# Narrow products set between wide ones, low parts by VectorE alone, gates and head scores moved, in a two-layer decoder trunk

## The chip, the cores and the metric

The kernel runs on one core of one Trainium2 chip. The metric is the device time of one execution in microseconds (us). One execution was also recorded by the hardware profiler; all rows of the profile come from it.

## The reference

A decoder trunk of two layers for 256 tokens of width 1024, with 256 memory tokens. Layer 0 begins with one combined input projection. Its columns feed a gated DeltaNet mixer (4 heads of 128) and a dilated attention mixer (8 heads of 64):

```python
qkv, z, beta_in, a_in, qkv_d = jnp.split(x @ w_in, [...], axis=-1)
qkv = jax.nn.silu(causal_dwconv(qkv, conv_w))          # 4 taps
q = l2norm(q) * DN_HEAD_DIM ** -0.5 ; k = l2norm(k)    # sums of squares per head
beta = jax.nn.sigmoid(beta_in)                         # gates
g = -jnp.exp(a_log) * jax.nn.softplus(a_in + dt_bias)  # decay, then its cumsum
```

The DeltaNet part solves a triangular system per head, which the kernel does by seven levels of block inversion. The dilated attention takes a softmax of masked scores for each of its 8 heads. Layer 1 begins with a short gated convolution instead. Each layer then attends into the memory tokens and applies a mixture of 16 experts, of which two of one group are chosen for each token. Every sublayer ends with a layer norm of the scaled input plus its result.

## The kernel before, in words

**Steps.** The work is a list of steps, each a tuple such as ("qkv", 1, 0), made by trunk_steps (L81). TAKES (L175) and the function takes (L190) say which engines have a part in a step. Each engine walks the same list in order and does its own part of each step that it takes: TensorE (PE), ScalarE (ACT), VectorE (DVE), GpSimd (POOL). Each engine counts its finished steps on a semaphore, and at(engine, step) is the count that another engine waits for. So a part that waits holds up every later part on its engine. In particular, VectorE and ScalarE begin their part of a step that TensorE takes only when TensorE's part is counted.

**Banks.** Results of TensorE go to the 8 banks of PSUM in the order of the steps; a step waits until the step eight before it has been emptied.

**Split products.** Most projections are computed from float32 operands cut in two: a high part (rounded, made by ScalarE) and a low part (the rest, made by VectorE). A product of 256 columns has 48 passes of 128x256: for each of two halves and each of 8 slices k, high by low, high by high, low by high (by_feature_split L1780, by_token_split L1792). The parts of the weights are made in a step ("w_split", s). The function with_weight_splits (L68) puts it right ahead of an earlier product: for most, right ahead of the product before s, with whatever stands there in the list. ScalarE writes the high parts to two buffers in turn, so it also waits until TensorE has finished the product two before. For the qkv products GpSimd makes the second half of the low part (L834 to L840), and VectorE only the first (L1606 to L1611).

**The first stretch.** ("qkv", s, m) is the projection for a quarter of q, k and v (s is 0, 1, 2): ScalarE evicts it, VectorE adds three taps of the convolution for each of two channels (L1439), and ("silu", s, m) is ScalarE's activation. The first of them, ("qkv", 0, 0), is not split; its passes are in ("qkv_first",) and ("qkv_second",). ("qd", m), ("vd", m) and ("kd", m) are the projections for the dilated attention. ("levels", i) are masks made by VectorE.

**Narrow products.** ("ba",) is 16 float32 products with 8 columns each, two passes a product (L2039 to L2044); VectorE copies the result and adds the bias. ("gates",) has two exponentials and a logarithm on ScalarE, each with a table load of its own, then VectorE's part. ("cumsum",) is one small product. ("sumsq",) is squares on GpSimd, 16 products with one column each (L2067 to L2074) and a logarithm on ScalarE; ("cols",) takes exponentials of it.

**Levels.** After the projections come ("rowg", t) to ("inv0", t), t being one of two halves of the tokens. Then, for k from 1 to 6, blk (GpSimd), inv_v, inv_u and inv_x. Between inv_v and inv_u stand pieces of the dilated attention, in the list heads: d_scores, d_probs, d_pT, d_pv, and the transposes of the memory tokens, memT. The tokens are loaded once ("kd", 1) is done (L700).

**Routing.** At the end of the cross-attention of each layer, ("route", l, t) multiplies by the router (16 products of 16 columns in passes). In layer 1 the steps ("warm", 0) and ("warm", 1) are products whose result nothing reads.

Of the kernel before, what the change touches and what calls it, by code (L numbers as in the profile page):

```python
# [42 lines left out]
P = 128  # L43
# [37 lines left out]
def trunk_steps():  # L81
# [28 lines left out]
    def projected_normed(l, s, *between):  # L110
# [4 lines left out]
        def hT(t):  # L115
# [10 lines left out]
          ("ba",), ("silu", 1, 0), ("gates",), ("qkv", 2, 0), ("silu", 1, 1), ("qkv", 2, 1), ("cumsum",), ("silu", 2, 0), ("qd", 0),  # L126
          ("silu", 2, 1), ("levels", 0), ("sumsq",), ("cols",), ("qd", 1), ("levels", 1), ("vd", 0), ("levels", 2),
# [6 lines left out]
    heads = [[("d_scores", 0)],  # L134
             [("d_probs", 0), ("d_scores", 1)] + memT[0:2],
# [19 lines left out]
    a += projected_normed(0, 1, ("xk", 1, 0)) + [("route", 0, 1), ("gain_scale", 0), ("route_soft", 0), ("xk", 1, 1),  # L155
# [34 lines left out]
def takes(step):  # L190
    if step[0] == "w_split" and step[1][0] == "qkv":
        return (ACT, DVE, POOL)
    if step[0] in ("xT", "memT", "hT"):
        return (PE, ACT) if step[-1] == 0 else (PE, DVE)
    if step == ("qkv", 0, 0):
        return (ACT, DVE)
    return TAKES[step[0]]
# [6 lines left out]
def trunk_kernel(nc, x, mem, ab_w_in, ab_conv_w, ab_a_log, ab_dt_bias, ab_norm_w, ab_w_out, sc_w_in, sc_conv_w,  # L204
# [111 lines left out]
    with ExitStack() as ctx:  # L316
# [462 lines left out]
        def _(pool):  # L779
# [11 lines left out]
            for step in steps:  # L791
# [42 lines left out]
                elif kind == "w_split":  # L834

                    pool.wait_ge(*at(ACT, step))
                    n, w, low = split_cols(step[1])
                    k = slice(KD // 2, KD)
                    done(nc.gpsimd.tensor_tensor(low[:, k, :], w[:, k, :],  # L839
                                                 w_high[split_no[step[1]] % 2][:, k, :].bitcast(F32), ALU.subtract))  # L840
# [337 lines left out]
        def _(dve):  # L1178
# [176 lines left out]
            for n, seg in enumerate(segments):  # L1355
                if n:
                    experts(n - 1)
                for step in seg:
# [247 lines left out]
                    elif kind == "w_split":  # L1606
# [3 lines left out]
                        k = slice(0, KD // 2 if POOL in takes(step) else KD)  # L1610
                        done(V.tensor_tensor(low[:, k, :], w[:, k, :], w_high[i % 2][:, k, :].bitcast(F32), ALU.subtract))  # L1611
# [119 lines left out]
        def _(pe):  # L1731
# [37 lines left out]
            def split_parts(step):  # L1769
# [8 lines left out]
                return w_high[split_no[step] % 2], split_cols(step)[2]  # L1778

# [223 lines left out]
            for n, seg in enumerate(segments):  # L2003
                if n:
                    experts(n - 1)
                for step in seg:
# [23 lines left out]
                    elif kind == "warm":  # L2030

                        for k in range((2, 4)[step[1]]):
# [6 lines left out]
                    elif kind == "ba":  # L2039
                        pe.wait_ge(wba_in, 16)  # L2040
                        for t in range(NT):
                            ins = chain(b[:, t * 2 * NH:(t + 1) * 2 * NH],
                                        [(hT[:, k, t * P:(t + 1) * P], wba[:, k, :]) for k in range(KD)])
                        done(ins)  # L2044
# [16 lines left out]
                    elif kind in ("qd", "kd"):  # L2061
                        by_feature_split(step)
                    elif kind == "vd":
# [223 lines left out]
```

## Time and profile before

| | us |
|---|---|
| median of 3 runs | 1025.56 (1025.44 to 1026.41) |
| profiled execution | 1025.98 |
| its span | 1024.1 |
| TensorE matmul busy | 961.9 (94%) |
| VectorE busy | 440.0 (43%) |
| ScalarE busy | 266.2 (26%) |
| GpSimd busy | 48.6 (5%) |
| DMA | 281.00 MB, mean 274 GB/s |

The span runs from the first to the last instruction; times in rows count from its start. Matmuls overlap in the pipeline, so TensorE's busy time is not its peak rate. A float32 product appears as two passes, a pass being one weight load and one matmul. "L1746" is the line of a helper that many steps share, so stretches of time are read and not the line alone.

### The profile page before, as it was taken

The page shows a single profiled execution, that of the slowest core. Times are in us where ns is not written, and L with a number is a line of the kernel's source. Part 1 is how long each engine was busy: PE and PEld are TensorE (multiplying, and loading weights), DVE is VectorE, ACT ScalarE, POOL GpSimd, SP SyncE. Part 2 cuts the span into 40 slices and gives each one's busy share as a digit, 9 for nine tenths or more (in the row PEclk, how much of TensorE's full clock was granted, in tenths as well). Part 3 has the DMA queues.
Part 4 walks back from the last instruction along what each step waited for, and adds up shares of the span by engine and source line. Part 5 has one row for each costly group of instructions (what it writes and reads, how often), then busy time and mean ns, then how long its engine had stood idle before and what let it go on. Part 6 is the DMA issues. An engine that isn't in the chain of part 4 may idle for free.

```text
span 1024.1 us, 13486 instructions
## 1 busy us (share of the span) xinstructions
PE 961.9 (94%) x5436; PEld 636.8 (62%) x5436; DVE 440.0 (43%) x777; ACT 266.2 (26%) x415; POOL 48.6 (5%) x56
## 2 busy tenths in 40 slices
PE   6899899999999899999998999999999899999994
PEld 6899896489975734343433799769955443434332
DVE  4665665445444433222221665655345332322216
ACT  3553437323421311111110433223312111111100
POOL 3230320000000000000000000000000000000000
PEclk9989999999999999999999999999998999999997
DMA  9935300544429299999999974408349699999991
GB/s 344 337 110 168 121 1 1 205 165 164 164 85 405 110 384 425 423 423 427 422 424 411 389 262 169 164 1 318 135 187 388 243 404 426 421 427 423 424 422 50
DMA packets 67496, 281.00 MB, mean 274 GB/s; under 512 B 6092, under 2 KB 6516, under 8 KB 42868
## 3 DMA queue, kind: packets, MB, share of 16 engines
q1 hardware_dynamic: 65200, 273.88, 67.5%
q10 hardware_dynamic: 2244, 6.38, 1.6%
q8 instruction: 38, 0.62, 0.2%
q14 instruction: 14, 0.11, 0.0%
HBM read 279.20 MB, written 1.05 MB: 274 GB/s over the span
## 4 chain that ended last, share of the span: by engine, by line
PE 84%; DVE 5%; ACT 4%; DMA 3%; issue 2%; POOL 1%; SPq 0%; DVEq 0%; ACTq 0%; POOLq 0%
PE ps L1746 41%; PE ps L1845 20%; PE ps L1854 11%; PE ps L1752 4%; PE ps L2191 2%; PE ps L1757 2%; DMA ring<-in_moe_w_down 2%; PE ps L2178 2%; DMA ring<-in_ab_w_in 1%; ACT split L1127 1%; DVE ring_low L1611 1%; ACT arena L901 1%; POOL ring_low L839 1%; PE ps L2033 1%; PE ps L2072 0%
## 5 line engine op out<-in xcount | busy, mean ns | idle before, releaser
L1746 PE MATMUL ps<-split 128*128 128x256 f32 x1312 | 240.4, 286 | 6.8 <-POOL ring_low L839 4.5
L1746 PEld LDWEIGHTS ps<-split 128*128 128x128 f32 x1312 | 205.2, 192 | 8.8 <-issue 5.6
L1845 PE MATMUL ps<-ring,hT 128*64 128x512 f32 x640 | 169.4, 595 | 0.0
L1746 PE MATMUL ps<-split,ring_low 128*128 128x256 f32 x496 | 141.3, 285 | 0.0
L1854 PE MATMUL ps<-ring,arena 128*64 128x512 f32 x512 | 114.1, 596 | 12.5 <-ACT arena L901 8.7
L1845 PE MATMUL ps<-arena,hT 128*64 128x512 f32 x384 | 113.3, 597 | 4.4 <-issue 4.4
L1611 DVE TENSOR_TENSOR ring_low<-ring,split 128x2048 fp32r<-128x2048 f32 (+1 forms) x41 | 92.2, 2254 | 56.6 <-ACT split L1127 56.6
L1274 DVE TENSOR_TENSOR arena<-arena,ps 128x512 f32<-128x512 f32 x16 | 17.3, 1080 | 192.8 <-PE ps L1845 192.8
L1845 PEld LDWEIGHTS ps<-ring,hT 128*64 128x64 f32 x640 | 56.2, 138 | 70.3 <-issue 70.1
L1746 PEld LDWEIGHTS ps<-split,ring_low 128*128 128x128 f32 x496 | 95.7, 193 | 0.0
L1127 ACT ACTIVATE split<-ring 128x2048 fp32r<-128x2048 f32 x41 | 77.9, 1908 | 58.6 <-PE ps L1746 53.2
L1854 PEld LDWEIGHTS ps<-ring,arena 128*64 128x64 f32 x512 | 36.7, 137 | 78.5 <-issue 70.6
L1845 PEld LDWEIGHTS ps<-arena,hT 128*64 128x64 f32 x384 | 36.6, 138 | 77.6 <-issue 77.6
L1228 DVE SCALAR_TENSOR_TENSOR outp_parts<-ps,arena,outp_parts 128x512 fp32r<-128x512 f32 x32 | 24.0, 751 | 94.7 <-ACT outp_parts L909 94.7
L1746 PE MATMUL ps<-ring,arena 128*128 128x512 f32 x128 | 56.0, 593 | 0.8 <-DVE arena L1723 0.8
L909 ACT ACTIVATE outp_parts<-ps,arena 128x512 fp32r<-128x512 f32 x32 | 22.0, 687 | 111.9 <-PE ps L1854 111.9
L1752 PE MATMUL ps<-arena 128*128 128x128 f32 x360 | 45.0, 283 | 4.1 <-POOL arena L848 2.1
L854 POOL TENSOR_TENSOR arena<-arena,nexp 128x1 f32<-128x1 f32 x12 | 6.8, 571 | 864.1 <-DVE arena L1568 864.1
L1752 PEld LDWEIGHTS ps<-arena 128*128 128x128 f32 x360 | 42.9, 198 | 5.8 <-DVE arena L1486 2.3
L1746 PE MATMUL ps<-ring_low,split 128*128 128x256 f32 x160 | 45.6, 285 | 0.0
L1746 PEld LDWEIGHTS ps<-ring,arena 128*128 128x128 f32 x128 | 24.0, 190 | 29.7 <-issue 28.7
L1253 DVE TENSOR_TENSOR h<-h,ps 128x512 f32<-128x512 f32 x64 | 39.9, 676 | 3.6 <-PE ps L1746 3.6
(272 smaller groups left out, 1109.4 us busy)
## 6 DMA issues: line engine op xcount, KB each, us to landing
ring<-in_moe_w_down SPq DMA_DIRECT2D x64, 1024.0 KB, 13.2
ring<-in_moe_w_up SPq DMA_DIRECT2D x48, 1024.0 KB, 15.0
ring<-in_moe_w_gate SPq DMA_DIRECT2D x32, 1024.0 KB, 10.9
arena<-in_moe_w_gate SPq DMA_DIRECT2D x32, 1024.0 KB, 16.1
ring<-in_xa_w_kv SPq DMA_DIRECT2D x8, 2048.0 KB, 8.1
arena<-in_moe_w_up SPq DMA_DIRECT2D x16, 1024.0 KB, 19.5
ring<-in_ab_w_in SPq DMA_DIRECT2D x6, 2048.0 KB, 16.2
ring<-in_sc_w_in SPq DMA_DIRECT2D x6, 2048.0 KB, 21.7
```

What stands on the lines that cost most here:

```text
L909: nc.scalar.activation(outp_high[:, half * BANK:(half + 1) * BANK], ps[:, O_BANK + half, :], ACTF.Copy, scale=gslot).then_inc(high_out, 1)
L1127: done(nc.scalar.activation(w_high[i % 2], w, ACTF.Copy))
L1228: return V.scalar_tensor_tensor(outp_low[:, c], ps[:, O_BANK + half, :], gslot, outp_high[:, c].bitcast(F32), ALU.mult, ALU.subtract)
L1253: V.tensor_tensor(hv, hv, ps[:, Y_BANK + i, :], ALU.add).then_inc(added, 1)
L1611: done(V.tensor_tensor(low[:, k, :], w[:, k, :], w_high[i % 2][:, k, :].bitcast(F32), ALU.subtract))
L1746: ins = M(dst, a, b, start=i == 0, stop=i == len(pairs) - 1)
L1752: ins = M(dst[:, hd * P:(hd + 1) * P], stationary(hd), moving(hd), start=True, stop=True)
L1757: ins = nc.tensor.transpose(dst[:, i * P:(i + 1) * P], src, ident[:])
L1845: ins = M(b[r, :], xgT[:, k, o + j * SLOTS:o + (j + 1) * SLOTS], w[j][:, k, :], start=k == 0, stop=k == KD - 1)
L1854: ins = M(b[r, :], hidT[:, k, r], slot_of(l, 2, j)[:, k, half * BANK:(half + 1) * BANK], start=k == 0, stop=k == 3)
L2178: ins = M(b, src[:, k, t * P:(t + 1) * P], w[:, k, :], start=k == early(s)[0], stop=False)
L2191: ins = M(b, src[:, k, t * P:(t + 1) * P], w[:, k, :], start=False, stop=k == late[-1])
```

## The change

Five edits. The low part of the qkv weights is made by VectorE alone. The products of ("ba",) are issued within ("qkv", 2, 1) and those of ("sumsq",) within ("vd", 0), one after the first of each three wide passes; the steps ("ba",) and ("sumsq",) of TensorE keep only their waits, and are counted when their last product is issued. The steps ba, gates, cumsum, sumsq and cols move in the list. ("d_scores", 0) and the first two memT steps move ahead of the first level. A step ("warm", 2) with one product is put ahead of ("route", 0, 1).

```diff
-          ("ba",), ("silu", 1, 0), ("gates",), ("qkv", 2, 0), ("silu", 1, 1), ("qkv", 2, 1), ("cumsum",), ("silu", 2, 0), ("qd", 0),
-          ("silu", 2, 1), ("levels", 0), ("sumsq",), ("cols",), ("qd", 1), ("levels", 1), ("vd", 0), ("levels", 2),
+          ("silu", 1, 0), ("qkv", 2, 0), ("silu", 1, 1), ("ba",), ("qkv", 2, 1), ("silu", 2, 0), ("qd", 0),
+          ("silu", 2, 1), ("levels", 0), ("gates",), ("qd", 1), ("levels", 1), ("cumsum",), ("sumsq",), ("vd", 0), ("cols",), ("levels", 2),
           ("vd", 1), ("levels", 3), ("kd", 0), ("kd", 1)]
...
-    heads = [[("d_scores", 0)],
-             [("d_probs", 0), ("d_scores", 1)] + memT[0:2],
+    a += [("d_scores", 0)] + memT[0:2]
+    heads = [[],
+             [("d_probs", 0), ("d_scores", 1)],
...
-    a += projected_normed(0, 1, ("xk", 1, 0)) + [("route", 0, 1), ("gain_scale", 0), ...
+    a += projected_normed(0, 1, ("xk", 1, 0)) + [("warm", 2), ("route", 0, 1), ("gain_scale", 0), ...
...
-    if step[0] == "w_split" and step[1][0] == "qkv":
-        return (ACT, DVE, POOL)
...
-                        k = slice(0, KD // 2 if POOL in takes(step) else KD)
-                        done(V.tensor_tensor(low[:, k, :], w[:, k, :], w_high[i % 2][:, k, :].bitcast(F32), ALU.subtract))
+                        done(V.tensor_tensor(low, w, w_high[i % 2].bitcast(F32), ALU.subtract))
...
+            def ba_product(j):
+                t, k = divmod(j, KD)
+                b = ps[:, bank_of[("ba",)], :]
+                return M(b[:, t * 2 * NH:(t + 1) * 2 * NH], hT[:, k, t * P:(t + 1) * P], wba[:, k, :],
+                         start=k == 0, stop=k == KD - 1)
+            def sumsq_product(j):
+                t, i = divmod(j, 8)
+                return M(ps[:, bank_of[("sumsq",)], j:j + 1], sq[:, i, t * P:(t + 1) * P], ones[:, 0:1], start=True, stop=True)
+            def by_feature_beside(step, product):
+                high, low = split_parts(step)
+                b = ps[:, bank_of[step], :]
+                for i in range(2):
+                    c = slice(i * P, (i + 1) * P)
+                    for k in range(KD):
+                        at_i = b[:, i * T:(i + 1) * T]
+                        M(at_i, high[:, k, c], x_low[:, k, :], start=k == 0, stop=False)
+                        if i * KD + k < 2 * KD - 1:
+                            product(i * KD + k)
+                        else:
+                            done(product(2 * KD - 1))
+                        M(at_i, high[:, k, c], x_high[:, k, :], start=False, stop=False)
+                        ins = M(at_i, low[:, k, c], x_high[:, k, :], start=False, stop=k == KD - 1)
+                done(ins)
...
-                        for k in range((2, 4)[step[1]]):
+                        for k in range((2, 4, 1)[step[1]]):
...
+                    elif step == ("qkv", 2, 1):
+                        by_feature_beside(step, ba_product)
...
+                    elif step == ("vd", 0):
+                        by_token_beside(step, sumsq_product)
```

by_token_beside does for ("vd", 0) what by_feature_beside does for ("qkv", 2, 1). Also gone are GpSimd's part of w_split and the loops that issued the narrow products in their own steps.

## Rows read from the trace of the kernel before

**Rows 1.** The page: the chain by engine, and the granted clock in 40 slices.
```profile
PE 84%; DVE 5%; ACT 4%; DMA 3%; issue 2%; POOL 1%; SPq 0%; DVEq 0%; ACTq 0%; POOLq 0%
...
PEclk9989999999999999999999999999998999999997
```

**Rows 2.** Waits up to 180 us: who waited for whom, us in total, times, longest.
```profile
PE ps L1746 <- POOL ring_low L839: 4.5, 2, 2.9
```

**Rows 3.** Windows: us; busy (x) of PE, PEld, DVE, ACT, POOL; granted clock; DMA share, GB/s.
```profile
36.00:40.00 4.00, 4.00 (x35) 4.00 (x35) 3.18 (x2) 0.00 (x0) 2.10 (x1) 1.00 1.05 390
41.50:44.00 2.50, 2.50 (x24) 2.50 (x24) 1.61 (x4) 2.48 (x4) 0.00 (x0) 1.00 1.05 387
44.60:47.60 3.00, 3.00 (x15) 3.00 (x16) 1.13 (x5) 1.70 (x5) 0.00 (x0) 0.50 1.03 384
68.40:69.00 0.60, 0.60 (x4) 0.60 (x5) 0.00 (x0) 0.00 (x0) 0.00 (x0) 0.50 0.00 0
69.50:74.50 5.00, 5.00 (x24) 5.00 (x25) 1.83 (x6) 3.70 (x6) 0.00 (x0) 0.50 0.00 0
...
109.40:112.70 3.30, 0.81 (x6) 0.42 (x4) 2.88 (x5) 2.35 (x10) 1.97 (x3) 0.98 0.31 109
112.90:115.90 3.00, 3.00 (x14) 3.00 (x15) 0.00 (x0) 0.60 (x1) 1.83 (x2) 0.50 0.00 0
...
32.30:35.10 2.80, 0.00 (x0) 0.00 (x0) 1.88 (x5) 2.80 (x4) 2.51 (x1) 1.00 1.03 389
```

**Rows 4.** The chain up to 180 us: start, length, what.
```profile
20.58 5.96 PE ps L1746 x48
...
53.53 5.95 PE ps L1746 x48
```

**Rows 5.** Timeline of VectorE: start, us, engine line op out<-in xcount [idle before <-releaser].
```profile
19.26 4.54 DVE L1611 TENSOR_TENSOR ring_low<-ring,split 128x1024 fp32r<-128x1024 f32 x2
...
31.37 1.23 DVE L1611 TENSOR_TENSOR ring_low<-ring,split 128x1024 fp32r<-128x1024 f32 x1 [0.61 <-ACT split L1127]
...
42.28 3.07 DVE L1439 SCALAR_TENSOR_TENSOR arena<-ps,par,arena 128x255 f32<-128x255 f32 x6 [3.10 <-ACT arena L995]
...
45.66 0.17 DVE L1416 SCALAR_TENSOR_TENSOR arena<-arena 128x8 f32<-128x8 f32 x1
...
63.70 2.28 DVE L1611 TENSOR_TENSOR ring_low<-ring,split 128x2048 fp32r<-128x2048 f32 x1
```

**Rows 6.** Timeline of ScalarE: gates, sumsq, and a high part of the weights.
```profile
46.29 1.28 ACT L983 ACT_TABLE_LOAD   x1
47.58 0.30 ACT L983 ACTIVATE arena<-arena,ones 128x8 f32<-128x8 f32 x1
...
69.44 0.27 ACT L1003 ACTIVATE arena<-ps,small 128x16 f32<-128x16 f32 x1 [1.57 <-PE ps L2072]
...
83.53 1.92 ACT L1127 ACTIVATE split<-ring 128x2048 fp32r<-128x2048 f32 x1 [3.33 <-PE ps L1746]
```

**Rows 7.** Timeline of GpSimd: its half of a low part.
```profile
31.41 3.40 POOL L839 TENSOR_TENSOR ring_low<-ring,split 128x1024 fp32r<-128x1024 f32 x1 [8.69 <-ACT split L1127]
```

**Rows 8.** Timeline of TensorE around the first two levels.
```profile
112.79 3.54 PE L1752 MATMUL ps<-arena 128*128 128x128 f32 x16 [2.09 <-POOL arena L848]
...
122.83 1.04 PE L1757 MATMUL ps<-ident,arena 128*128 128x128 f32 x8
...
127.60 0.57 PE L1752 MATMUL ps<-arena 128*128 128x128 f32 x3 [0.15 <-DVE arena L1493]
```

**Rows 9.** Timeline of TensorE around the routing of layer 0.
```profile
329.93 7.15 PE L1746 MATMUL ps<-memT,ring 128*128 128x256 f32 x32
...
339.51 1.99 PE L1746 MATMUL ps<-wr,hT 128*128 128x16 f32 x16 [1.55 <-DVE hT L1408]
341.34 8.78 PE L1746 MATMUL ps<-memT,ring 128*128 128x256 f32 x32
349.96 0.30 PE L2258 MATMUL ps<-arena,below 128*128 128x32 f32 x2
```

More of the change, by code:

```diff
@@ L153, in trunk_steps @@
     a += y[:1] + x_split("mem", 0) + y[1:] + ln[:6] + kv[:-1] + ln[6:] + kv[-1:] + x_split("xq", 0) + cross(0)
-    a += projected_normed(0, 1, ("xk", 1, 0)) + [("route", 0, 1), ("gain_scale", 0), ("route_soft", 0), ("xk", 1, 1),
+    a += projected_normed(0, 1, ("xk", 1, 0)) + [("warm", 2), ("route", 0, 1), ("gain_scale", 0), ("route_soft", 0), ("xk", 1, 1),
                                                  ("route_top", 0), ("weights", 0), ("place", 0)]
@@ L833, in _ @@
                     done(ins)
[L834 to L840, printed above, removed]
                 elif kind == "blk":
@@ L1778, in split_parts, with by_token_beside @@
                 return w_high[split_no[step] % 2], split_cols(step)[2]
+            def ba_product(j):
[21 more added lines that the diff above has]
+                done(ins)
+            def by_token_beside(step, product):
+                high, low = split_parts(step)
+                b = ps[:, bank_of[step], :]
+                for t in range(NT):
+                    c = slice(t * P, (t + 1) * P)
+                    for k in range(KD):
+                        at_t = b[:, t * T:(t + 1) * T]
+                        M(at_t, x_high[:, k, c], low[:, k, :], start=k == 0, stop=False)
+                        if t * KD + k < 2 * KD - 1:
+                            product(t * KD + k)
+                        else:
+                            done(product(2 * KD - 1))
+                        M(at_t, x_high[:, k, c], high[:, k, :], start=False, stop=False)
+                        ins = M(at_t, x_low[:, k, c], high[:, k, :], start=False, stop=k == KD - 1)
+                done(ins)
             def by_feature_split(step):
@@ L2040, in _ @@
                         pe.wait_ge(wba_in, 16)
[L2041 to L2044, printed above, removed]
+                    elif step == ("qkv", 2, 1):
+                        by_feature_beside(step, ba_product)
                     elif kind == "qkv":
@@ L2069, in _ @@
                         pe.wait_ge(*at(POOL, step))
-                        for t in range(NT):
-                            for i in range(8):
-                                ins = M(b[:, 8 * t + i:8 * t + i + 1], sq[:, i, t * P:(t + 1) * P], ones[:, 0:1],
-                                        start=True, stop=True)
-                        done(ins)
                     elif kind == "cumsum":
```

## The prediction

> **What bounds the kernel now.** The page was read first: TensorE carries 84% of the chain that ended last, and the granted clock is below full in a few slices [rows 1]. So a microsecond of TensorE waiting, or at the half clock, is a microsecond of the kernel, and the rest of the reading is confined to the places that the diff touches. The waits of TensorE up to 180 us come next: two waits for GpSimd's low parts, 4.5 us together [rows 2]. The windows then give the price of a product: a wide pass (256 columns) takes 4.00/35 to 4.00/34, 0.117 us; a narrow one (8 columns) 2.50/24 to 2.50/22, 0.112 us, although it streams a thirtieth of the columns; weight loads are busy throughout in both, so loading sets both. At the half clock a pass takes 3.00/14, 0.213 us, of either kind [rows 3]. The clock falls after some 3 us of narrow passes and after the thin stretch at 109 to 113 us; it stayed at 1.00 over the empty 2.8 us at 32.3 [rows 3]. The timelines of VectorE, ScalarE and GpSimd were read last, for what stands in each queue [rows 5 to 7].
>
> A product of 48 wide passes takes 48 x 0.119 = 5.7 us back to back, 5.96 with the latency of the last one [rows 4]. In what follows a row's start plus its length is its end.
>
> **The change part by part.** I walk through the products in order, since each part moves what is queued behind it. "High" is ScalarE's w_split (1.9 us [rows 6]), "low" VectorE's.
>
> *Low parts by VectorE alone.* A whole low part is 2.28 us on VectorE; half of one is 1.23, while GpSimd's half beside it took 3.40 [rows 5, 7]. At the start this costs: TensorE began ("qkv",0,1) at 20.58 [rows 4], when VectorE's first half, begun at 19.26 [rows 5], was in; the whole comes 2.28 - 1.23 = 1.05 later, so 21.6. The high part for ("qkv",1,1) hangs on the end of that product, so VectorE's part of it starts 1.05 later than 31.37 [rows 5], at 32.4, and ends at 34.7; TensorE follows at 34.85. Before it was GpSimd's end, 31.41 + 3.40 = 34.81 [rows 7], plus a hand-over of 0.35 (the five waits of the product are looked at in turn), 35.17. The net of this first exchange is only -0.3. Afterwards ("qkv",2,0) follows without a wait at 40.6, as ("ba",) no longer stands in front.
>
> *("qkv",2,1).* Gates and their two table loads are gone from ScalarE here (1.28 each, ended by the function at 47.58 [rows 6]). VectorE now sets the start: the taps of ("qkv",1,1) began 7.1 after its product, 35.17 to 42.28, and take 3.07 [rows 5]; so from 41.95 to 45.0, then the low part until 47.3. TensorE starts at 47.4 instead of 53.53 [rows 4], 6.1 earlier.
>
> *Narrow passes between wide ones.* 16 products of two passes are 32 x 0.112 = 3.6 us wherever they stand, as loading is already the bound of the wide stream. I take 3.6 (bounds: nothing, if the loads vanished behind the wide streams; 32 x 0.213 = 6.8 at the half clock). So ("qkv",2,1) with ba's products lasts 9.3, until 56.7. What goes is the clock loss of narrow-only stretches: about 3.1 us of wide passes at half after ba (0.50 at 44.6 to 47.6), 1 - 0.117/0.213 = 45% of it, 1.4; after sumsq over 6 us (0.50 at 68.4 and still at 74.5), 2.8 [rows 3].
>
> *What now waits behind ("ba",).* The step is queued on VectorE ahead of the low part of ("qd",0), because the function with_weight_splits inserts that low part right before ("qkv",2,1). VectorE waits for the sixteenth narrow product, which ends with the wide ones, then does ba (some 0.5, from the end of the taps 45.35 to 45.83 [rows 5]), then 2.28. TensorE starts ("qd",0) at 59.7: 3.0 of waiting, and all of the 6.1 is spent (before, the product ahead ended at 59.48 [rows 4]).
>
> *Gates behind the last activation.* ("qd",1) follows at 65.4 and ends at 71.1. ScalarE evicts ("qd",0) and does the last silu until 66.8 (an estimate: two functions of 512 columns, where one of 2048 takes 1.92 [rows 6], and the hand-over), then gates: two table loads of 1.28, three small functions and one of 0.30 [rows 6], 3.3, until 70.0; only then high for ("vd",0) until 71.8, low until 74.1. TensorE starts ("vd",0) at 74.2, 3.1 of waiting, and with sumsq's products takes 9.3: until 83.5, where it also ended before (83.53 [rows 6]). So nothing is left of the earlier starts.
>
> *What waits behind ("sumsq",).* ScalarE's part of sumsq is queued ahead of the high part of ("vd",1), inserted right before ("vd",0). It waits for the last narrow product, at the very end of ("vd",0). Then Ln 0.27, high 1.9, low 2.3 [rows 5, 6], about 4.5 with the hand-overs (bounds 4.2 and 5.2, with gates' table or one more load of 1.28 in part), with nothing for TensorE to do. Before, both parts were made during ("vd",0). So ("vd",1) starts at 88.0 instead of 83.4: **+4.5**. ("kd",0) and ("kd",1) keep their distances: VectorE's next low parts come within some tenths of their products; it holds 0.5 us of small work more there.
>
> *The clock behind that wait.* 4.5 us empty is longer than the thin stretch of 3.3 us (0.81 busy) after which the clock fell at 112.7, and ("inv_v",1) ran its passes at 0.213 [rows 3, 8]. A stretch of some 3.3 us at half costs 1.5 us; bounds 0 and 3.1 (the longer one, as after sumsq). I take **+1.5**.
>
> The Trainium skill, "TensorE: Matmul & The Clock Gate", section "HAM oscillation — how this bites in real kernels", says that bursts parted by waits each start again with a throttled array; by that rule the two waits of about 3 us would cost 1.5 each as well, +3 on the sum; the trace agrees only in part, as the clock stayed up over 2.8 empty us.
>
> *Head scores ahead of the first level.* TensorE waits 2.09 us there for GpSimd [rows 8]. The two memT steps (8 passes, 1.04 with the last latency, 0.9 of TensorE's time) and the scores of head 0 (two passes of 128 and two of 256 columns, as much as six of memT's, 0.65) go into it. That the memory tokens have come by then is taken from the old order, where the same steps began without a wait 11 us later [rows 8]; were they late, up to 1.5 of the gain is lost. The scores leave the path from between ("inv_v",1) and ("inv_u",1). With 1.5 us more work in the thin stretch the clock should hold: 3.54 becomes 1.8 [rows 8], less 0.4 for GpSimd's second block, which keeps its time (an estimate between 0 and 0.65). 0.65 + 1.75 - 0.4 = 2.0. At level 2 the memT passes go, 0.9, but VectorE, behind the probabilities of head 0, is next: it ended the wait at 127.60 [rows 8], and is relieved only of a copy of 512 columns, which I put at 0.6. **-2.6** (bounds -1.5 without the clock, -3.2).
>
> *("warm",2).* One 128x512 product (4 times a pass of 256 columns, 7.15/32 = 0.22 [rows 9]: 0.9 us) in the 1.55 us that TensorE waits before ("route",0,1) [rows 9]. The following ("xk",1,1) took 8.78 against 7.15 for its like, and TensorE went on from it to ("place",0) without waiting [rows 9]. **-1.6** if the clock holds, 0 if not; were there no wait, it would cost 0.9.
>
> Sum: 4.5 + 1.5 - 2.6 - 1.6 = **+1.8**. The experts behind start when TensorE comes to them, and the transfers with them, so it carries through. The profiled execution took 1025.98, its span is 1024.1; 1025.98 + 1.8 = 1027.8. The median, 1025.56, lies 0.4 below that execution, so the forecast in terms of the median is **1027.4**.
>
> **The rivals.**
> (A) *The array stays slow through ("vd",0).* The wait of 3.1 us before ("vd",0) may drop the clock, being nearly as long as the thin stretch of 3.3 [rows 3]. What comes next is not wide work but the mixture, 80 passes; after sumsq, where narrow passes still ran at the half clock ahead of the wide ones, it stayed at half from 68.4 to 74.5 at least [rows 3]. If it doesn't return in the mixture, 80 x (0.213 - 0.115) = 7.8 are added: 1035.2. For it: the wait follows directly. Against: the clock held at 32.3 over nearly as much.
> (B) *Narrow passes hide.* If a narrow product's loads were drawn behind the wide streams, each mixture would shrink from 9.3 towards 5.7, and as the end of each sets the waits behind it, all of it counts: 2 x -3.6 if both loads of a product hide (1020.2), half if one of the two does (1023.8); I put it between, 1022.0, faster. Against: the loads are busy all of the time in the wide stretch (4.00 of 4.00 [rows 3]). It decides from a narrow pass of under 0.07 us. The Trainium skill's same page, section "Step-by-step: what each phase is for", says that a load is pulled ahead of running matmuls, so that it passes beside them; by that alone this would be the outcome; in the wide stretch of the trace the loads are already back to back.
> (C) *No clock losses at all*: as the forecast without the 1.5, 1025.9, no change.
> (D) *The first wait drops the clock too*, ("qd",0) runs partly at half: +1.5, 1028.9.
>
> **How the numbers follow.** Forecast 0.36, A 0.27, B 0.09, C 0.13, D 0.15. No change is within 0.2%, 1023.5 to 1027.6, which is about what can be told. The forecast has its own range, 1025 to 1030, as its bounds on clock and warm move it by 1.5 each; it lies on the edge, so half of it, all of A and nearly all of D are slower: 0.57. C and the other half are no change: 0.32. B and tails of C: 0.11 faster. The range reaches to A and not to B: 1023.3 to 1036.0.
>
> **What would show it.** In the waits of the new kernel: TensorE waiting for VectorE's ring_low three times before ("qd",0), ("vd",0), ("vd",1), of 2.9, 3.1 and 4.5 us, and no wait for GpSimd's. Product starts at 21.6, 47.4, 59.7, 74.2 and 88.0. Windows inside the mixtures at 1.00 with 0.115 us a pass, or at 0.50 in ("vd",0) for A. ("inv_v",1) at 1.8 us, the wait ahead of it near 0.6. ("xk",1,1) near 7.1. The forecast is wrong if ("vd",1) starts without a long wait, or if the mixtures last under 8.5 us.

## The result and the profile after

The changed kernel took 1039.01 us, the median of four executions (1034.53 to 1040.12), against 1025.92 of the kernel before, executed beside it: a ratio of 1.0116 with a 95% interval of 1.0082 to 1.0149. It is slower by 13.1 us, where +1.8 was forecast, and lies outside the range given (1023.3 to 1036.0). Its profiled execution took 1038.4, with a span of 1036.5, 12.4 longer than the span before.

The chain of waits of the kernel after, from 19 us to the first level (start, length, what; the products are L1737, the second mixture L1813). It answers to [rows 4]:

```profile
19.44 11.68 PE ps L1737 x96
32.78 11.68 PE ps L1737 x96
...
55.21 2.22 DVE ring_low L1602
57.63 8.34 PE ps L1737 x48
...
67.12 1.28 ACT L972
...
70.44 1.81 ACT split L1119
72.27 2.30 DVE ring_low L1602
...
75.40 0.22 PE ps L1813
...
77.43 0.42 PE ps L1813
...
90.44 1.91 ACT split L1119
92.37 2.30 DVE ring_low L1602
94.87 20.02 PE ps L1737 x144
```

Three stretches without TensorE are on it (ba's copy and a low part behind the mixture; gates' table loads, high and low; high and low behind sumsq). The prediction had all three. What it didn't have is the doubling from 0.22 to 0.42 at L1813, inside ("vd", 0), and ("qd", 0) taking 8.34 for 48 passes, where a product of 48 took 5.95 before [rows 4].

The waits of TensorE after, up to 180 us (what waits, what ended it, total, times, longest), against [rows 2]:

```profile
PE ps L1737 <- DVE ring_low L1602: 6.7, 2, 4.0
...
PE ps L1808 <- DVE ring_low L1602: 3.1, 1, 3.1
PE ps L1737 <- ACT split L1119: 2.7, 1, 2.7
```

No wait for GpSimd's ring_low is left. In its place stand 2.7 before ("qd", 0) and 4.0 before ("vd", 1) in the first row, and 3.1 before ("vd", 0). The last row is the wait ahead of the first split product, which was there before too (1.67 then).

The windows after (stretch; length; busy time and number of TensorE's matmuls and weight loads, of VectorE, ScalarE, GpSimd; granted clock as a share of 2.4 GHz; DMA), against [rows 3]:

```profile
45.60:54.60 9.00, 9.00 (x79) 9.00 (x80) 2.89 (x6) 2.23 (x2) 4.03 (x4) 1.00 0.85 313
54.70:57.60 2.90, 0.23 (x2) 0.03 (x1) 2.83 (x5) 2.63 (x4) 0.00 (x0) 0.75 0.47 120
57.70:63.00 5.30, 5.30 (x25) 5.30 (x26) 5.09 (x9) 0.61 (x1) 0.00 (x0) 0.50 0.86 326
63.10:71.40 8.30, 8.30 (x72) 8.30 (x72) 2.16 (x11) 5.35 (x9) 0.00 (x0) 1.00 0.01 2
71.60:74.90 3.30, 0.19 (x3) 0.10 (x2) 2.60 (x3) 1.12 (x2) 0.00 (x0) 1.00 0.64 155
75.00:76.60 1.60, 1.60 (x14) 1.60 (x15) 0.98 (x5) 0.00 (x0) 0.00 (x0) 1.00 1.05 410
76.80:90.30 13.50, 13.50 (x65) 13.50 (x65) 0.00 (x0) 0.04 (x1) 0.00 (x0) 0.50 0.16 61
90.60:94.80 4.20, 0.26 (x2) 0.00 (x0) 2.43 (x2) 4.17 (x6) 0.00 (x0) 0.50 0.00 0
94.90:100.50 5.60, 5.60 (x26) 5.60 (x27) 5.04 (x12) 0.96 (x1) 0.00 (x0) 0.50 0.00 0
100.80:114.80 14.00, 14.00 (x119) 13.89 (x118) 5.26 (x8) 3.10 (x3) 0.00 (x0) 1.00 0.43 151
```

The first mixture runs at full clock, 9.00/79 = 0.114 us a pass, as forecast. The clock falls in the first wait (0.75 over that window) and is back at 63.0. It holds over the second wait, falls at 76.7, two microseconds into the second mixture, and stays at half (1.2 GHz of 2.4) through that mixture, the third wait and the first 5.7 us of the next three products, until 100.6. Passes run at half for 5.3 + 13.5 + 5.6 = 24.4 us; at 45% each ([rows 3]: 0.117 against 0.213), 11.0 us are lost, where the forecast had 1.5. The 9.5 between them are most of the miss of 11.3.

Behind the projections the loss stops. The starts of GpSimd's blocks in the levels (the last row is that of the third level), kernel before and then after:

```profile
107.61 2.32 POOL L848 TENSOR_TENSOR arena<-arena,levels 128x512 f32<-128x512 f32 x2 [46.51 <-DVE arena L1472]
...
128.86 2.29 POOL L848 TENSOR_TENSOR arena<-arena,levels 128x512 f32<-128x512 f32 x2 [5.00 <-PE ps L1752]
```

```profile
121.81 2.32 POOL L840 TENSOR_TENSOR arena<-arena,levels 128x512 f32<-128x512 f32 x2 [71.67 <-DVE arena L1464]
...
140.61 2.27 POOL L840 TENSOR_TENSOR arena<-arena,levels 128x512 f32<-128x512 f32 x2 [4.41 <-PE ps L1743]
```

21.25 us before and 18.80 after: the head scores won 2.45. So the first block comes 14.2 later, 2.45 come back, and the rest is nearly even (+0.6 up to the end).

### The profile page after: what moved, and what is told of

Read it like the earlier page. It is cut to its first block, busy times and chain, and to the rows that moved or that the text cites. A ratio compares the mean times of both kernels' runs of the same rounds, so it can differ in the third digit from the quotient of the medians.

```text
span 1036.5 us, 13479 instructions
## 1 busy us (share of the span) xinstructions
PE 966.6 (93%) x5438; PEld 640.8 (62%) x5438; DVE 441.0 (43%) x777; ACT 263.4 (25%) x413; POOL 32.1 (3%) x51
## 3 DMA queue, kind: packets, MB, share of 16 engines
HBM read 279.20 MB, written 1.05 MB: 270 GB/s over the span
## 4 chain that ended last, share of the span: by engine, by line
PE 82%; DVE 5%; DMA 5%; ACT 4%; issue 2%; SPq 1%; POOL 0%; DVEq 0%; ACTq 0%
PE ps L1737 40%; PE ps L1882 19%; PE ps L1891 11%; DMA ring<-in_moe_w_down 4%; PE ps L1743 3%; PE ps L2223 2%; PE ps L1748 2%; PE ps L2210 2%; DVE ring_low L1602 2%; DMA ring<-in_ab_w_in 1%; ACT split L1119 1%; ACT arena L893 1%; PE ps L1813 1%; PE ps L2070 1%; ACT arena L1135 0%
## 5 line engine op out<-in xcount | busy, mean ns | idle before, releaser
L1737 PE MATMUL ps<-split 128*128 128x256 f32 x1248 | 229.6, 287 | 7.7 <-DVE ring_low L1602 3.3
L1737 PEld LDWEIGHTS ps<-split 128*128 128x128 f32 x1248 | 196.2, 193 | 9.7 <-DVE ring_low L1602 5.6
L1737 PE MATMUL ps<-split,ring_low 128*128 128x256 f32 x480 | 136.2, 284 | 0.0
L1602 DVE TENSOR_TENSOR ring_low<-ring,split 128x2048 fp32r<-128x2048 f32 x41 | 93.6, 2288 | 68.2 <-ACT split L1119 68.2
L1737 PEld LDWEIGHTS ps<-split,ring_low 128*128 128x128 f32 x480 | 91.9, 191 | 0.0
L1882 PEld LDWEIGHTS ps<-arena,hT 128*64 128x64 f32 x384 | 36.2, 137 | 75.8 <-issue 75.8
L1737 PE MATMUL ps<-ring,arena 128*128 128x512 f32 x128 | 56.0, 593 | 0.8 <-DVE arena L1714 0.8
L1737 PE MATMUL ps<-ring_low,split 128*128 128x256 f32 x144 | 42.5, 295 | 4.0 <-DVE ring_low L1602 4.0
L1737 PEld LDWEIGHTS ps<-ring,arena 128*128 128x128 f32 x128 | 24.0, 190 | 29.7 <-issue 28.7
L1737 PE MATMUL ps<-outp_parts,marks 128*128 128x512 f32 x128 | 34.5, 409 | 3.5 <-DVE outp_parts L1220 3.5
## 6 DMA issues: line engine op xcount, KB each, us to landing
ring<-in_moe_w_down SPq DMA_DIRECT2D x64, 1024.0 KB, 13.1
```

Source lines behind the costliest of these rows:

```text
L1602: done(V.tensor_tensor(low, w, w_high[i % 2].bitcast(F32), ALU.subtract))
L1737: ins = M(dst, a, b, start=i == 0, stop=i == len(pairs) - 1)
L1882: ins = M(b[r, :], xgT[:, k, o + j * SLOTS:o + (j + 1) * SLOTS], w[j][:, k, :], start=k == 0, stop=k == KD - 1)
```

## The experiments

Ratios are to the kernel before, executed in turn with the experiment on the same chip (1025.3 to 1026.6 us there), with the 95% interval.

| | us | ratio |
|---|---|---|
| 1 the three split parts ahead | 1022.01 | 0.9953 [0.9931, 0.9976] |
| 2 the split part of ("vd", 1) ahead | 1035.2 | 1.0094 [1.0062, 1.0126] |
| 3 two waits filled | 1032.53 | 1.0061 [1.0045, 1.0077] |
| 4 kernel before, head scores moved | 1022.93 | 0.9967 [0.9948, 0.9986] |
| 5 the change, unedited | 1036.87 | 1.0090 [1.0058, 1.0123] |
| 6 the change, narrow products in blocks | 1020.88 | 0.9935 [0.9910, 0.9960] |
| 7 as 2, narrow ones late in ("vd", 0) | 1026.02 | 0.9998 [0.9980, 1.0015] |
| 8 kernel before, ("warm", 2) | 1025.68 | 0.9994 [0.9977, 1.0011] |
| 9 kernel before, low parts by VectorE | 1023.79 | 0.9973 [0.9949, 0.9996] |
| 10 narrow products in the gaps | 1019.67 | 0.9935 [0.9909, 0.9961] |
| 11 as 10, split part of ("kd", 1) ahead | 1016.73 | 0.9916 [0.9898, 0.9933] |
| 12 as 6 | 1019.93 | 0.9938 [0.9924, 0.9953] |

**1. What stands queued behind the narrow products.** The steps w_split are moved in the finished list:

```diff
-    return with_weight_splits(a), with_weight_splits(b), c
+    first = with_weight_splits(a)
+    for split, late in ((("w_split", ("qd", 0)), ("ba",)), (("w_split", ("vd", 0)), ("gates",)), (("w_split", ("vd", 1)), ("sumsq",)),):
+        first.remove(split)
+        first.insert(first.index(late), split)
+    return first, with_weight_splits(b), c
```

> The changed kernel, with the high and low part of the weights of ("qd",0), ("vd",0) and ("vd",1) queued ahead of the steps ("ba",), ("gates",) and ("sumsq",). Theory W (TensorE's three waits of 2.7, 3.1 and 4.0 us are the cause, and they also bring the granted clock down, 6.8 us and 23.9 us at half after them): the waits go (9.8 us) and so does what 30.7 us at half cost, 45% of it or 13.8 us: 1039.0 - 23.6 = about 1015 to 1018, and windows at 1.00 through ("vd",0). Rival M (narrow passes between wide ones keep or bring the clock down whatever stands ahead): the waits go, the mixture of ("vd",0) still runs at 0.213 us a pass: 1022 to 1029.

Measured 1022.0, and its windows:

```profile
45.60:60.30 14.70, 14.70 (x127) 14.70 (x128) 10.01 (x17) 5.59 (x6) 6.08 (x4) 1.00 0.82 286
61.60:82.90 21.30, 21.09 (x177) 20.87 (x178) 12.30 (x33) 11.46 (x16) 0.00 (x0) 1.00 0.31 109
```

With the waits gone, both mixtures run at full clock from end to end, so a mixture doesn't bring it down by itself. The time itself lies outside W's 1015 to 1018 and at the near edge of M's; it is the windows that speak for W. In the profile most of what W had is there, from the first split product to the first inversion: 19.49 to 108.34, 88.9 us, against 107.6 in the changed kernel (19.44 to 127.00), 18.7 less. The expected 23.6 was too much for two reasons: gaps of 0.9 before ("qd", 1), 0.2 before ("cumsum",) and 1.3 before ("kd", 0) came up behind the removed waits, and the half clock had been counted over idle time as well (30.7 us instead of the 24.4 in which passes ran). The medians moved by 15 to 17.

**2. The last wait alone.** The same edit with the last pair only.

> The changed kernel with the parts of the weights of ("vd",1) alone queued ahead of ("sumsq",). It takes away the wait of 4.0 us before ("vd",1) and leaves the one of 3.1 us before ("vd",0). Theory W: the clock falls at the start of ("vd",0) as before, since the wait ahead of it is there; about 4 us are won and the half clock ends no later: 1033 to 1035. Rival V (the clock stays down so long because the wait before ("vd",1) lies inside the stretch): with the wait gone the clock is back before or at the start of ("vd",1): 1028 to 1032.

```profile
72.50:75.70 3.20, 0.11 (x1) 0.01 (x1) 2.59 (x3) 2.82 (x3) 0.00 (x0) 1.00 0.49 145
75.80:77.60 1.80, 1.80 (x16) 1.80 (x17) 1.70 (x6) 0.00 (x0) 0.00 (x0) 1.00 1.05 411
77.80:91.20 13.40, 13.40 (x65) 13.40 (x65) 1.29 (x1) 0.25 (x1) 0.00 (x0) 0.50 0.16 59
91.40:94.70 3.30, 3.30 (x17) 3.30 (x17) 2.23 (x9) 3.29 (x5) 0.00 (x0) 0.50 0.00 0
94.90:98.00 3.10, 3.10 (x29) 3.10 (x28) 3.06 (x3) 0.00 (x0) 0.00 (x0) 1.00 0.00 0
```

1035.2, at the upper end of what W said; V falls. TensorE is never idle from 75.8 on, and still the clock is half to the end of the mixture; 3.5 us into the wide passes behind it, it is back. That TensorE was busy was not enough here to bring it back.

**3. The waits filled.**

```diff
-          ("silu", 1, 0), ("qkv", 2, 0), ("silu", 1, 1), ("ba",), ("qkv", 2, 1), ("silu", 2, 0), ("qd", 0),
-          ("silu", 2, 1), ("levels", 0), ("gates",), ("qd", 1), ("levels", 1), ("cumsum",), ("sumsq",), ("vd", 0), ("cols",), ("levels", 2),
+          ("silu", 1, 0), ("qkv", 2, 0), ("silu", 1, 1), ("ba",), ("qkv", 2, 1), ("silu", 2, 0), ("warm", 4), ("qd", 0),
+          ("silu", 2, 1), ("levels", 0), ("gates",), ("qd", 1), ("levels", 1), ("cumsum",), ("warm", 3), ("sumsq",), ("vd", 0), ("cols",), ("levels", 2),
...
-                        for k in range((2, 4, 1)[step[1]]):
+                        for k in range((2, 4, 1, 3, 3)[step[1]]):
```

> The changed kernel with three 128x512 products whose result nobody reads (0.9 us each) put before ("qd",0) and three before ("sumsq",) and ("vd",0), in the two waits for VectorE's low parts (2.7 and 3.1 us). The order of everything else, and the wait of 4.0 us before ("vd",1), stay. Theory W (an idle array brings the clock down): the clock stays at 1.00 over both waits and through the mixture of ("vd",0); about 9 to 11 of the 14 us that the half clock costs are won: 1028 to 1030. Rival M (the mixtures bring it down): the clock falls as before, 1038 to 1040.

```profile
57.10:60.10 3.00, 2.93 (x9) 1.15 (x8) 2.88 (x5) 2.60 (x4) 0.00 (x0) 1.00 0.46 105
71.80:75.00 3.20, 2.81 (x9) 1.02 (x7) 2.55 (x3) 1.06 (x2) 0.00 (x0) 1.00 0.63 163
75.10:84.20 9.10, 9.10 (x79) 9.10 (x80) 0.99 (x6) 0.00 (x0) 0.00 (x0) 1.00 0.45 170
84.40:88.80 4.40, 0.15 (x2) 0.00 (x0) 2.45 (x2) 4.37 (x7) 0.00 (x0) 0.65 0.00 0
88.90:92.40 3.50, 3.50 (x16) 3.50 (x17) 3.29 (x12) 0.93 (x1) 0.00 (x0) 0.50 0.00 0
```

The order is that of the change, and nothing starts earlier by itself; with unread products in two waits the clock is at 1.00 over both and through the mixture. M falls. The time, 1032.5, is above W's 1028 to 1030. From the first split product to the first inversion it takes 98.2 us (21.88 to 120.12), 9.3 less than the changed kernel, as expected; the medians, 4.3 and 6.5 apart, show less of it. In the profiled executions 2.4 of the 9.3 go to a later start of the first split product (21.88 against 19.44; it lies anywhere from 18.7 to 22.0 in the fourteen traces), and 2.2 are lost behind the first inversion, which stays open. Over the wait that wasn't filled, 4.3 us, the clock falls.

**5. The change once more**, on the chip of experiments 6 to 8.

> The changed kernel with no edit, beside the others of this call, so that each of them can be held against it on one chip. 1037 to 1040 if the first four runs were typical; 1034 to 1036 if the other experiments, which all won less than expected, mean that those four were high.

1036.9, between the two guesses. Its own profiled execution took 1044.4: there the clock was also half from 21.3 to 28.1, in the first split products, behind the wait of 2.74 that the change had lengthened from 1.67. That happened in three of the eleven profiled executions with this longer wait (5, 9 and 12) and in none of the three with the shorter one (before, 4 and 8). It fits the spread, but three aren't enough to show it.

**6. The narrow products in blocks.** The order of the steps stays that of the change.

```diff
                         pe.wait_ge(wba_in, 16)
-                    elif step == ("qkv", 2, 1):
-                        by_feature_beside(step, ba_product)
+                        for j in range(2 * KD):
+                            ins = ba_product(j)
+                        done(ins)
...
-                    elif step == ("vd", 0):
-                        by_token_beside(step, sumsq_product)
...
                         pe.wait_ge(*at(POOL, step))
+                        for j in range(2 * KD):
+                            ins = sumsq_product(j)
+                        done(ins)
```

> The changed kernel with the narrow products of ba and sumsq as one block each at their own step, ahead of the wide products, as the kernel before had them; the order of all steps stays that of the change. Theory Q (the mixtures cost by what stands queued behind their last narrow product: VectorE's ba ahead of the low part of ("qd",0), ScalarE's sumsq ahead of the high part of ("vd",1)): the waits before ("qd",0) and ("vd",1) go (2.7 and 4.0 us), the one before ("vd",0) is about 2 us, the clock falls for 3.4 us after each narrow block as in the kernel before: 1022 to 1027. Rival G (gates behind the last activation alone keeps the long stretch at half: the clock falls at ("vd",0) and stays): one wait fewer, but 17 us at half: 1030 to 1035.

```profile
46.40:50.80 4.40, 4.40 (x41) 4.40 (x40) 3.77 (x8) 3.34 (x4) 2.66 (x3) 1.00 1.05 387
51.00:54.20 3.20, 3.20 (x18) 3.20 (x17) 3.17 (x3) 0.00 (x0) 1.18 (x2) 0.50 0.54 198
...
74.90:78.10 3.20, 3.20 (x17) 3.20 (x17) 2.29 (x1) 2.48 (x5) 0.00 (x0) 0.50 0.73 271
```

1020.9, a little below what Q expected (the wait of about 2 us before ("vd", 0) isn't there either, as the block of sumsq stands in it) and 16.0 below the changed kernel on the same chip: setting the narrow products between the wide ones, with the queues as they are, is the edit that made the change slow (the first experiment keeps it, moves what is queued, and is fast as well), and the other edits together are faster than the kernel before (0.9935). G falls, as no long stretch at half is left with gates where the change put it. Behind each block the clock is at half for 3.4 us, which costs 1.5 us; the mixtures were free of that in the first experiment. The mixtures' cost is their late last narrow product. Twice an engine's small part waits for it, with the next weights behind it in the queue. For the changed kernel (timelines of VectorE and ScalarE; in brackets the idle time and what ended it):

```profile
54.64 0.17 DVE L1404 COPY arena<-ps 128x16 f32<-128x16 f32 x1 [5.96 <-PE ps L1775]
...
55.13 2.29 DVE L1602 TENSOR_TENSOR ring_low<-ring,split 128x2048 fp32r<-128x2048 f32 x1
```

```profile
90.26 0.27 ACT L995 ACTIVATE arena<-ps,small 128x16 f32<-128x16 f32 x1 [17.54 <-PE ps L1781]
90.44 1.90 ACT L1119 ACTIVATE split<-ring 128x2048 fp32r<-128x2048 f32 x1
```

VectorE was idle for 6.0 and ScalarE for 17.5 us, ahead of work that TensorE then waited for.

**7. Where the narrow ones stand in the mixture.** From experiment 2:

```diff
-                        if t * KD + k < 2 * KD - 1:
-                            product(t * KD + k)
-                        else:
-                            done(product(2 * KD - 1))
+                        if t == 1:
+                            product(2 * k)
+                            extra = product(2 * k + 1)
+                            if k == KD - 1:
+                                done(extra)
```

> The kernel of the second experiment (parts of the weights of ("vd",1) ahead of ("sumsq",)), with the sixteen narrow products of ("vd",0) all in its second half, two behind each first wide pass: its first 24 passes are wide ones only. The wait of 3.2 us before ("vd",0) stays, so the clock falls 2 us into it again. Theory H (at half clock, passes with narrow ones among them don't bring the clock back, wide ones do, as they did some 4 us into ("vd",1) in the third experiment): the clock is back before the middle of ("vd",0), 3.4 to 6.8 us at half there instead of 17.1: 1028 to 1031. Rival T (the stretch is that long for another reason, and its length doesn't depend on the passes): 17 us at half again, 1034 to 1036.

```profile
74.00:77.20 3.20, 0.08 (x1) 0.00 (x1) 2.59 (x3) 2.82 (x3) 0.00 (x0) 1.00 0.57 151
77.30:86.30 9.00, 9.00 (x79) 9.00 (x79) 3.18 (x6) 0.00 (x0) 0.00 (x0) 1.00 0.46 177
```

1026.0, below what H expected. The wait is as long as in experiment 2, and the same 80 passes follow it, but the first 24 are wide: in this execution the clock doesn't fall there at all. So the long loss in the changed kernel needs the wait and the mixture behind it together, as experiments 1 and 3 kept the mixture without the idle wait and lost nothing in it. It isn't shown that wide passes behind a wait hold the clock up. In the profile of experiment 5 it fell at 79.2, 1.4 us before the first pass of the mixture; and the first wait, before ("qd", 0), has a mixture ahead and wide passes behind, and the clock fell over it or behind it in all four traces that have it (the changed kernel, 2, 5 and 7). What wide passes do change is how long a loss lasts: these 24 were not put to that test, but elsewhere the clock came back 3.5 and 3.7 us into wide passes (experiments 2 and 3; 5.3 and 5.7 in the changed kernel), and in the mixture behind the second wait it never did.

**4, 8, 9. Three parts by themselves, on the kernel before.**

```diff
-    heads = [[("d_scores", 0)],
-             [("d_probs", 0), ("d_scores", 1)] + memT[0:2],
+    a += [("d_scores", 0)] + memT[0:2]
+    heads = [[],
+             [("d_probs", 0), ("d_scores", 1)],
```

> The kernel before with the scores of head 0 and the first two transposes of the memory tokens moved ahead of the first level, and nothing else. The forecast of the prediction for this part: -2.6 us (1023.3), ("inv_v",1) at 1.8 us instead of 3.54. Rival: the wait for GpSimd only gets shorter by the work that goes into it and the clock falls as before: -1.1 us (1024.8). Rival: VectorE or ScalarE, which must empty the three results, come later to the first level by as much: 0 (1025.9).

```profile
112.53 7.68 PE L1753 MATMUL ps<-arena 128*128 128x128 f32 x64 [0.57 <-ACT memT L956]
...
126.13 2.28 POOL L849 TENSOR_TENSOR arena<-arena,levels 128x512 f32<-128x512 f32 x2 [4.41 <-PE ps L1753]
```

Ratio 0.9967, 3.2 us by the medians. From its first block (107.33) to that of level 3 it is 18.80, as in the changed kernel: 2.45 less than before. The wait of 2.09 for GpSimd [rows 8] has become one of 0.57 for the eviction of the memory tokens, and no pass of ("inv_v", 1) runs at half. The clock's part isn't all due to the edit: the profile of experiment 8 has the old order and the wait of 2.09, its clock held there too, and the same distance is 19.97 (106.94 to 126.91). So 1.17 of the 2.45 are the work that moved, and 1.28 are a fall that came in two of the three traces with the old order (before and 9) and in none of the eleven with the new one.

```diff
-    a += projected_normed(0, 1, ("xk", 1, 0)) + [("route", 0, 1), ("gain_scale", 0), ("route_soft", 0), ("xk", 1, 1),
+    a += projected_normed(0, 1, ("xk", 1, 0)) + [("warm", 2), ("route", 0, 1), ("gain_scale", 0), ("route_soft", 0), ("xk", 1, 1),
...
-                        for k in range((2, 4)[step[1]]):
+                        for k in range((2, 4, 1)[step[1]]):
```

> The kernel before with the one unread 128x512 product before ("route",0,1), and nothing else. The forecast of the prediction: the stretch of 3.4 us at half near 341 us goes, -1.6 us (1024.3). Rival: that stretch isn't caused by the wait there (in the experiments so far one such stretch stood at 353, 552, 577, 542 us or nowhere): it shows up at another place, 0 (1025.9), or +0.9 if the product is not hidden.

```profile
335.87 1.02 PE L2033 MATMUL ps<-h,ident 128*128 128x512 f32 x2
337.58 1.93 PE L1746 MATMUL ps<-wr,hT 128*128 128x16 f32 x16 [0.69 <-DVE hT L1408]
339.36 8.84 PE L1746 MATMUL ps<-memT,ring 128*128 128x256 f32 x32
```

The product is hidden (the wait is 0.69 instead of 1.55) and ("xk", 1, 1) still takes 8.84: no change. In experiment 4, with the wait of 1.55 and no such product, it took 7.15. So the product doesn't decide on this stretch; what does stays open. Over all traces the clock fell in it in four of eleven with the product (the changed kernel, 8, 10 and 12) and in two of three without (before and 9), too few to tell a small effect from none, and the interval of the ratio, from 2.4 us faster to 1.1 slower, holds the forecast -1.6 as well.

```diff
-    if step[0] == "w_split" and step[1][0] == "qkv":
-        return (ACT, DVE, POOL)
```

> The kernel before with the low parts of the weights of ("qkv",...) by VectorE alone, and nothing else. By the steps of the prediction: +1.05 at the start of ("qkv",0,1) (VectorE's whole part takes 2.28 where its half took 1.23), -0.3 - 1.05 = nearly nothing at the end of the first exchange; in the changed kernel's trace the wait before ("qkv",1,1) is indeed 1.9 instead of 3.2. ("qkv",2,1) can start up to 0.5 earlier, as VectorE isn't slowed by GpSimd. Sum -0.5 to +0.5: 1025.5 to 1026.5. Rival: VectorE is the bound of this stretch and its three more halves count: +3, 1029.

Ratio 0.9973, 1.5 us by the medians, so faster than expected by some 1 us. The rival falls: VectorE isn't the bound. Between the first and the second pair of products the gap is 1.63 instead of 2.92. The one of 1.60 before ("qkv", 2, 1) is gone, but one of 1.68 stands before ("qd", 0) now. In its profile the part up to the first inversion takes the 92.2 us that it took before; 1.5 of them are the half clock in its first products, of which experiment 5 told.

**10, 11. Towards a faster version.** From the changed kernel, ba's products go into two gaps, and more split parts are queued ahead:

```diff
+    for split, late in ((("w_split", ("vd", 0)), ("gates",)), (("w_split", ("vd", 1)), ("sumsq",)),
+                        (("w_split", ("kd", 0)), ("sumsq",)), (("w_split", ("qd", 1)), ("qkv", 2, 1)),
+                        (("cumsum",), ("cols",))):
...
+                        for j in range(KD, 2 * KD):
+                            ins = ba_product(j)
...
+                        if step == ("qkv", 1, 1):
...
+                            for j in range(KD):
+                                ba_product(j)
```

> A version meant to beat both kernels, from what the experiments showed. From the changed kernel: ba's sixteen narrow products in two blocks of 1.8 us, ahead of ("qkv",1,1), where TensorE waits 1.9 us for VectorE, and behind ("qkv",2,0), where it waits 1.4; sumsq's stay among the wide passes of ("vd",0); the parts of the weights of ("qd",1) are queued ahead of ("qkv",2,1), those of ("vd",0) ahead of ("gates",), those of ("vd",1) and ("kd",0) ahead of ("sumsq",), and ("cumsum",) stands behind ("vd",0). Against the kernel of the sixth experiment (1020.9): 1.8 for ba in the gaps, 3 for two stretches at half that go, 1.2 and 0.5 for the waits before ("qd",1) and in front of cumsum: 1014 to 1017. Rival: VectorE, whose taps and low parts were ahead by little, becomes the bound and makes new waits of the same length; only the clock is won: 1018 to 1020.

1019.7: the rival's figure, and above the 1014 to 1017 expected. The windows hold no half clock up to 300 us, but TensorE waits 2.2 us before ("kd", 1), for a low part that stands behind VectorE's masks:

```profile
86.92 0.35 DVE L1391 TENSOR_SCALAR shut<-arena 128x384 bf16<-128x384 f32 x1
87.19 2.29 DVE L1608 TENSOR_TENSOR ring_low<-ring,split 128x2048 fp32r<-128x2048 f32 x1
```

Experiment 11 adds (("w_split", ("kd", 1)), ("levels", 3)) to that list.

> The kernel of the tenth experiment with the parts of the weights of ("kd",1) queued ahead of ("levels",3). There TensorE waited 2.5 us before ("kd",1), because VectorE's low part (87.19 to 89.5) stood behind the 2.5 us of small operations of ("levels",3). Expected: this wait goes, -2.4: 1017 to 1018 if that kernel's 1019.7 is its level. Rival: what hangs on ("kd",1) isn't what the first level waits for; the 2.4 come back as a longer wait for VectorE or GpSimd there: 1019.5.

1016.7, the fastest: 9.8 us (0.84%) below the kernel before and some 20 below the changed one. The window of its projections:

```profile
20.00:110.00 90.00, 88.13 (x747) 87.16 (x746) 63.84 (x115) 45.48 (x77) 11.46 (x11) 1.00 0.66 233
```

Experiment 12 is the sixth once more, on the chip of the eleventh.

> The kernel of the sixth experiment (narrow products in blocks, all else as in the change), unedited, beside the one above, so that the two can be compared on one chip. 1019 to 1022, ratio to the kernel before 0.992 to 0.997.

1019.9, so 3.2 us lie between the two on one chip; their intervals (0.9898 to 0.9933 and 0.9924 to 0.9953) overlap, so that the eleventh is faster than the sixth isn't shown clear of the noise. That both are faster than the kernel before is.

## Why the prediction was wrong

Its steps, counted from the first split product (forecast at 21.6; it began at 19.44, as the transfers came earlier in that execution; the wait ahead of it grew from 1.67 to 2.74, by 1.07 against 1.05 forecast):

| start of | forecast | measured |
|---|---|---|
| ("qkv", 1, 1) | 13.3 | 13.3 |
| ("qkv", 2, 1) | 25.8 | 26.1 |
| ("qd", 0) | 38.1 | 38.2 |
| ("vd", 0) | 52.6 | 55.5 |
| ("vd", 1) | 66.4 | 75.4 |
| end of ("kd", 1) | 85.3 | 95.5 |

The last forecast is 66.4 with 17.4 for three products (two take 11.68 in the chain above) and the 1.5 for the clock.

- *The queues*: right. All three waits came at their places, behind the instructions named, with 2.7, 3.1 and 4.0 us (forecast 3.0, 3.1, 4.5), and at full clock the mixture's pass cost what was forecast. B falls: a narrow pass isn't hidden.
- *"The clock behind that wait"*: the step that failed. It allowed one loss, 1.5 us, behind the longest wait. The first wait brought a loss too (rival D, priced at 1.5): ("qd", 0) took 8.34 instead of 5.95, which is 2.4 of the 2.9 by which ("vd", 0) came late. In the second mixture 6.1 more went (rival A, 7.8), and 1.1 beyond the 1.5 in ("vd", 1). A and D, held at 0.27 and 0.15, came together; as each had been worked out for itself, the range ended at 1036.0, with A alone.
- *Why it failed*: one thing was argued from one row of one execution. "It stayed at 1.00 over the empty 2.8 us at 32.3" [rows 3] is the wait before ("qkv", 1, 1), with wide passes on both sides. Experiment 8 has the same wait with the same code around it, and in its profile the clock fell over it:

```profile
30.40:33.20 2.80, 0.00 (x0) 0.00 (x0) 1.89 (x5) 2.80 (x4) 2.52 (x1) 0.90 0.91 319
33.30:36.10 2.80, 2.80 (x13) 2.80 (x14) 2.73 (x4) 0.42 (x1) 2.30 (x1) 0.50 1.05 404
```

In the kernel before and in experiment 4 it held: one fall in three. The two shorter waits of the changed kernel (2.7 and 3.1 us), each with a mixture on one side, had one in every trace, four of four and three of three. So the row could not show that the clock holds over waits near 3 us, not even between wide passes. The row that spoke for A, the half clock from 68.4 to 74.5, was read and then given less weight than the empty one. That a mixture next to a wait makes the fall more likely fits these counts and isn't shown by an experiment of its own; that a fallen clock doesn't come back in the mixture is what the rows of experiment 2 show.
- The Trainium skill, "TensorE: Matmul & The Clock Gate", section "HAM oscillation — how this bites in real kernels", which was weighed in the prediction, has each burst behind a wait start throttled again. The trace agrees at ("qd", 0), and in part at ("vd", 0), where the clock held over the wait and fell 1.8 us later; at ("vd", 1) the burst starts at half, but the clock had been there since the mixture. In experiment 7 it holds at 1.00 behind the same 3.2 us of waiting.
- *Head scores*: right in size, 2.45 against 2.6, with the wait ahead of ("inv_v", 1) at 0.57 (forecast 0.6). In part that is luck: 1.28 of it is the clock, which fell in the execution that was read and held in that of experiment 8.
- *("warm", 2)*: wrong. It went into the wait as forecast (0.69 instead of 1.55), and the stretch at half stayed in the changed kernel and in experiment 8, so nothing was won in these two instead of 1.6; the medians of experiment 8 are 0.4 apart.
- *Low parts by VectorE alone*: its net was put at -0.3 with the first start's +1.05 beside it; alone it won 1.5 by the medians, 0.4 to 5.2 by the interval of the ratio (experiment 9).

The sum up to ("kd", 1) missed by 10.2, the warm product by 1.6, against which the earlier start of this execution (2.2) stands: 9.6 of the 10.6 between the forecast for one execution, 1027.8, and 1038.4.

## What to carry to other kernels

A small product set between the passes of a large one finishes only at the end of the large one; before doing so, look at what is queued behind its reader on the other engines, and queue the next operands ahead of that reader. When a change adds several waits of near the length at which the clock has fallen elsewhere in the trace, price the clock for all of them together, and take the half clock as lasting until the next stretch of wide passes only. A comparison row for a wait must have the same work on both sides of it, not only the same length, and what the clock did over it in one execution must be looked up in others before a forecast rests on it.

## What the runs showed of the hardware

- The clock, once at half, didn't come back over 13.4 us in which TensorE was never idle (3 wide passes to 2 narrow ones, experiment 2), and came back 3.5 to 6.1 us into wide passes (experiments 2, 3 and 5 and the changed kernel). The same mixture at full clock kept it for 9 us (experiments 1 and 3).
- A wait of 3.2 us followed by a mixture: half from 1.8 us into it (experiment 2). The same wait followed by 24 wide passes and then the narrow ones: full throughout in the one profiled execution (experiment 7).
- The same wait in the same code brings the clock down in one execution and not in another: that of 2.9 us between wide passes in one of three (experiment 8), that of 2.7 us at the start in three of eleven (5, 9 and 12), that of 2.1 us before ("inv_v", 1) in two of three (before and 9). That of 2.7 us behind the first mixture did so in four of four.
- With unread products in a wait (TensorE busy for 2.81 of 3.20 us) the clock was at 1.00 throughout (experiment 3). One such product in a wait of 1.55 us at the routing left the stretch at half behind it where it was (experiment 8).
